# A bound on the indices of the expert gathers, and another order in the first chunk of a Mamba-2 scan

## The diff under test

Every gather of pairs 1 to 14 gets an upper bound for its indices: 512 for pair 1, so that all its rows are copied, and 511 for pairs 2 to 14, so that index 512 is out of bounds, is no error, and its place in `xb` keeps what the buffer held. The gather of the loop stays as it was. In the first chunk of the scan, ScalarE does the second group of differences after two SiLUs instead of ahead of them, and VectorE scales the first two groups of chunk 1 between the second and the third group of weights of chunk 0.

```diff
-                pool.indirect_dma_start(xb[:, pr % 2, :], None, h_rows, bass.IndirectOffsetOnAxis(idx_all[:, pr:pr + 1], 0)) \
-                    .then_inc(xb_loaded[pr % 2], 16)
+                pool.indirect_dma_start(xb[:, pr % 2, :], None, h_rows, bass.IndirectOffsetOnAxis(idx_all[:, pr:pr + 1], 0),
+                                        bounds_check=T - 1 if pr >= 2 else T, oob_is_err=False).then_inc(xb_loaded[pr % 2], 16)
...
             gaps(0, 0)
-            gaps(0, 1)
             conv_silu(22)
             conv_silu(23)
+            gaps(0, 1)
             act.drain()
             exps(0, 0)
             exps(0, 1)
...
             dve.drain()
-            for g in range(M2_G):
-                weights(0, g)
+            weights(0, 0)
+            weights(0, 1)
+            times_dt(1, 0)
+            times_dt(1, 1)
+            weights(0, 2)
+            weights(0, 3)
             for c in range(M2_NC):
                 more = c + 1 < M2_NC
                 if more:
                     dve.drain()
                     mask_cb(c + 1)
-                    times_dt(c + 1, 0)
-                    times_dt(c + 1, 1)
+                    if c:
+                        times_dt(c + 1, 0)
+                        times_dt(c + 1, 1)
                     add_y(c, 0)
```

## The program it belongs to

```python
# experts: every token goes to TOP_K = 2 of 32 experts; an empty place is token t, a row of zeros
h_pad = jnp.concatenate([h, jnp.zeros((1, d), h.dtype)], axis=0)
xb = h_pad[tok]
y = (jax.nn.silu(xb @ w_gate[e]) * (xb @ w_up[e])) @ w_down[e]
out = jnp.zeros((t + 1, d), ys.dtype).at[buf_tok].add(ys.reshape(-1, d))

# Mamba-2: chunks of 128 tokens, 4 groups of 8 heads
xdt = xs * dt[..., None]
l_mat = jnp.exp(_segsum(a_dt))
cb = jnp.einsum('bclgn,bcsgn->bcgls', c_in, b_in)
y_diag = jnp.einsum('bcgls,bgrcls,bcsgrp->bclgrp', cb, l_mat, xdt)
decay_states = jnp.exp(a_cs[..., -1:] - a_cs)
states = jnp.einsum('bclgn,bgrcl,bclgrp->bcgrpn', b_in, decay_states, xdt)
y_off = jnp.einsum('bclgn,bcgrpn,bgrcl->bclgrp', c_in, prev, jnp.exp(a_cs))
```

## The kernel as it stood

| | |
|---|---|
| time, median of 3 runs | 2352.12 us (2350.67 to 2356.09) |
| profiled execution: its time, its span | 2357.93 us, 2356.2 us |
| mean granted clock of TensorE | 0.949 |
| busy: PE, PEld, DVE, ACT, POOL | 2100.0, 1390.3, 1123.4, 674.1, 162.5 us |
| DMA | 459.19 MB, mean 195 GB/s |
| chain that ended last | PE 68%, DMA 14%, DVE 6%, issue 4%, ACT 3% |

### One profiled run, no edit

How to read it: one execution, slowest core, us unless ns; L and a number is a source line. 1 busy time by engine, 2 the same in 40 slices (tenths; PEclk the granted TensorE clock), 3 DMA queues, 4 the chain that set the end, 5 groups by cost and what they waited for, 6 DMA issues and landing times.

```text
span 2356.2 us, 23658 instructions
## 1 busy us (share of the span) xinstructions
PE 2100.0 (89%) x9320; PEld 1390.3 (59%) x9320; DVE 1123.4 (48%) x1607; ACT 674.1 (29%) x1029; POOL 162.5 (7%) x172
## 2 busy tenths in 40 slices
PE   6999997987777778889899999899769898999998
PEld 2544443322222226667688888777557676888886
DVE  1866853120111106894465555577684464433434
ACT  3123422110100105313232232243573432322321
POOL 0011101023000023000000000000120000000000
PEclk8999998999999988989899999999889998999999
DMA  9746565999999994212344544223432222232321
GB/s 390 276 143 223 201 263 179 403 428 427 428 427 426 429 402 152 81 63 72 125 163 150 186 169 160 101 90 125 144 108 90 72 90 71 93 104 89 107 90 54
DMA packets 119377, 459.19 MB, mean 195 GB/s; under 512 B 8020, under 2 KB 17272, under 8 KB 104056
## 3 DMA queue, kind: packets, MB, share of 16 engines
q1 hardware_dynamic: 92856, 369.85, 41.3%
q0 software_dynamic: 21312, 79.73, 9.6%
q10 hardware_dynamic: 5120, 8.39, 1.0%
HBM read 436.88 MB, written 21.06 MB: 194 GB/s over the span
## 4 chain that ended last, share of the span: by engine, by line
PE 68%; DMA 14%; DVE 6%; issue 4%; ACT 3%; DVEq 2%; POOLq 1%; POOL 1%; SPq 0%; PEldq 0%; ACTq 0%; PEld 0%
PE PS L739 14%; PE PS L742 14%; PE PS L743 14%; DMA work<-in_w_gu 7%; PE PS L825 5%; DMA ring<-in_w_gu 3%; PE PS L1111 3%; PE PS L1130 2%; DMA work<-in_ada_w_2T 2%; PE PS L954 2%; PE PS L1239 2%; PE PS L759 2%; PE PS L762 2%; PE PS L763 2%; POOLq L623 1%
## 5 line engine op out<-in xcount | busy, mean ns | idle before, releaser
L743 PE MATMUL PS<-work_f32r,work_f32r 128*128 128x512 f32 x1440 | 562.6, 391 | 0.0
L739 PE MATMUL PS<-work_f32r,work_f32r 128*128 128x512 f32 x768 | 301.2, 392 | 8.0 <-DVE work_f32r L2802 8.0
L2076 DVE TENSOR_TENSOR ring_f32r<-ring,work_f32r 128x2048 fp32r<-128x2048 f32 x100 | 228.0, 2290 | 165.8 <-ACT work_f32r L1497 165.6
L743 PEld LDWEIGHTS PS<-work_f32r,work_f32r 128*128 128x128 f32 x1440 | 271.8, 189 | 56.5
L742 PE MATMUL PS<-work_f32r,ring_f32r 128*128 128x512 f32 x768 | 300.5, 391 | 0.0
L1497 ACT ACTIVATE work_f32r<-ring 128x2048 fp32r<-128x2048 f32 x100 | 189.9, 1910 | 315.2 <-DMA ring<-in_mlp_w 246.3
L739 PE MATMUL PS<-h_f32r,work_f32r 128*128 128x512 f32 x672 | 264.2, 393 | 4.0 <-DVE norm_buf L2788 4.0
L742 PE MATMUL PS<-h_f32r,ring_f32r 128*128 128x512 f32 x672 | 262.3, 390 | 0.0
L1111 PE MATMUL PS<-work 128*64 128x512 f32 x752 | 186.6, 646 | 65.0 <-DMA work<-in_w_gu 60.6
L2369 DVE TENSOR_TENSOR work<-work,PS 128x256 f32<-128x256 f32 x32 | 13.5, 422 | 337.2 <-ACT work L1709 337.2
L739 PEld LDWEIGHTS PS<-work_f32r,work_f32r 128*128 128x128 f32 x768 | 145.3, 189 | 38.5 <-issue 8.6
(11 more groups left out here) (414 smaller groups left out, 2794.3 us busy)
## 6 DMA issues: line engine op xcount, KB each, us to landing
work<-in_w_gu SPq DMA_DIRECT2D x47, 2048.0 KB, 23.7
ring<-in_mlp_w SPq DMA_DIRECT2D x64, 1024.0 KB, 5.3
work<-in_w_dn SPq DMA_DIRECT2D x24, 2048.0 KB, 28.0
ring<-in_w_gu SPq DMA_DIRECT2D x16, 2048.0 KB, 23.5
work<-in_ada_w_2T POOLq DMA_DIRECT2D x48, 512.0 KB, 3.9
work<-in_ada_w_2T POOLq DMA_DIRECT2D x16, 1536.0 KB, 6.9
ring<-in_m_w_in SPq DMA_DIRECT2D x20, 1024.0 KB, 5.1
work<-in_w_adaT POOLq DMA_DIRECT2D x8, 2048.0 KB, 10.1
```

Source lines behind the costliest of these rows:

```text
L739: mm = nc.tensor.matmul(PS[:, bank + k, :], f32r(w_of), f32r(hi(c)), start=first and c == 0, stop=False)
L743: mm = nc.tensor.matmul(PS[:, bank + k, :], f32r(w_of), f32r(lo(c)), start=False, stop=last and c == 3)
L2076: tt(f32r(ring[:, s, at, :]), ring[:, s, at, :], f32r(tiles[s][:, at, :]), ALU.subtract).then_inc(w_split, 1)
```

## A guess before measuring

The prediction took the expert stage as paced by full DMA engines moving weights, and the scan by TensorE's waits. 2352.1 - 7 (gathers) - 4 (scan) = 2341 us, range 2335 to 2351.

## On the chip

New time over old: 0.9958, so close to no change.

| | before | after |
|---|---|---|
| time, median of 20 runs each | 2352.48 us (2347.5 to 2357.01) | 2342.23 us (2338.77 to 2350.4) |
| profiled execution: its time, its span | 2357.93 us, 2356.2 us | 2343.23 us, 2341.5 us |
| mean granted clock of TensorE | 0.949 | 0.954 |
| DMA | 459.19 MB | 455.81 MB |

The ratio after to before is 0.9958, with a 95% interval of 0.9949 to 0.9966, so the change saves about 9.9 us (2352.48 x 0.0042), where 11 were forecast. The two profiled executions are 14.7 us apart, so not all of their difference is the change's. The next groups take it apart.

What follows compares the result with a forecast made beforehand.

Steps and rivals of the forecast that it cites:

- The bytes that the gathers leave out: Expert stage: 13 bounded gathers skip 3.4 MB of empty places, 8.0 us at 426 GB/s; counted as 7 us.
- The doubt whether left-out places fall evenly on the 16 engines: Expert-stage gathers: if an engine serves neighbouring partitions, the fullest saves little; 7 us counted instead of 8.0.
- The scan: Mamba-2 stage, first chunk reordered: about 4 us remain saved, and later chunks keep them.
- The limit that the forecast named: Scan: chunk 1's mask still comes at 1693.90 behind the last weights; the first state product moves from 1699 to about 1695.
- The first products within the chunk: Scan, chunk 0: they end near 1691 instead of 1699, as chunk 1's dt products no longer stand behind the last weights.
- Who earns the scan's gain: Mamba-2 stage: ScalarE's order costs nothing and turns B and C some 2 us sooner; the gain is on VectorE.
- The strongest way to a slower kernel: Gather descriptors slower to build or land, about 1 us at 13 pairs, no traffic saved: 2361 us; chance of slower 0.04.

## Afterwards

### Why the prediction was nearly right, and where it was not

The change did two things: it gave 13 gathers of token rows an index bound, so that empty places move nothing, and it reordered ScalarE and VectorE in the first chunk of a Mamba-2 scan. The forecast was 2341 us, 11 less than before; measured were 2342.23 us, ratio 0.9958 (0.9949 to 0.9966), 9.9 us less. The main cause is the traffic: about 7 us by the profiles, 6.4 us by the runs with this edit alone, come from 3.37 MB that the DMA engines no longer move in a stage that they bound. The rest, about 4 us, is the scan's.

**The bytes that the gathers leave out, forecast 7 us: cause and size right, the last microsecond by luck.** The forecast took 64 empty places of 4 KB in each of 13 gathers, 3.4 MB, 8.0 us at 426 GB/s, and held back 1 us in case the left-out places were uneven over the engines. The profile counts 824 packets that shrank, 3.37 MB. With the bound alone the kernel is 6.4 us faster (0.9973, 0.9959 to 0.9986), and the part of the expert stage from the turn of pair 1 to the last issue of down weights is 427.6 us; in five traces that leave nothing out it is 433.5 to 435.0. The DMA share is 1.01 before and after, which is why a byte that isn't moved is time. The traffic as the cause is shown from three sides: with the checked form of the gather and all bytes moved the stretch is 434.6 us; with empty places that copy rows of their own the kernel takes the same time as before (0.9998, 0.9988 to 1.0008); and with nearly all places left out, twice the bytes, it gains 15.3 us (0.9935, 0.9914 to 0.9956) and the stretch is 15.0 us shorter. These lengths are good to about 1 us, so why the gain is 6.9 and not 7.9 us stays open.

**The doubt whether left-out places fall evenly on the 16 engines: unfounded.** If an engine served neighbouring partitions, the fullest would have kept its bytes, and the gain would have been small. It was 6.9 us of the 7.9 that 3.37 MB take at 427 GB/s, and the second 3.43 MB gave 8.1 us. No trace here names the engine of a place. The Trainium skill (DMA: Bandwidth & Descriptors, The descriptor swizzle) lists for one 1 MiB transfer to 128 partitions that an engine writes four partitions and the four that lie 32 higher; if a gather of 128 rows follows that rule, which no run here shows, an expert with 32 tokens in 64 places puts four filled and four empty places on each of its engines, and that agrees with the gain that was measured.

**The scan, forecast 4 us: the size right.** From the sums' first transpose to the first matmul of the next projection the stretch went from 103.1 to 99.3 us. The scan's order alone gave 99.3 us too, and the kernel with it 0.998 (0.9969 to 0.999), 4.7 us. The limit that the forecast named is the one that held: the mask of chunk 1 still stands behind the last weights, at 21.8 us into the stretch before and 21.9 after, and the first state product waits 2.28 us for it; it moved by 4.2 us. The first products within the chunk ended 6.6 us sooner, not the 8 that the forecast gave them: they started 5.7 us sooner, and took 1.09 us where they had taken 1.98.

**Who earns the scan's gain: the step that failed.** The prediction said that ScalarE's order costs nothing and that "the gain is on VectorE". With VectorE's order alone the stretch is 101.0 us, so it saves 2.1 us against the trace of before and 2.5 us against the mean of all five traces with both old orders (103.5); ScalarE's order brings the other 1.7 us. I had seen that B and C would be turned some 2 us sooner and given it no value, since nothing further along was waiting for them. Indeed the mask of chunk 1 and the first state product start no earlier for it. What differs is how fast TensorE runs from there on: the state product's two matmuls took 2.04 us at a granted clock of 0.56 in that window with VectorE's order alone, and 1.10 us at 0.90 with both. ScalarE's next differences, which wait for the products behind them, then started 1.1 us later, and the next chunk 1.2 us later. The clock as the reason is read from one trace with VectorE's order alone and two with both, and wasn't isolated; which of TensorE's waits brings its slow spell there isn't shown.

**The strongest way to a slower kernel**, gathers that are dearer to build and land late: a gather costs GpSimd 988 ns instead of 938, and lands 11.1 us after its issue instead of 11.3 (medians).

The forecast sum of 11 us lies within the interval of the measured gain (8.0 to 12.0 us by the ratio). The single profiled executions are 14.7 us apart, and some 4 of these are no part of the change: 1.5 us at the last experts, whose matmuls ran at a clock of 0.52 before and 1.00 after, and 3 us in the part behind them, where the one execution before was slower than the seven others.

### What to carry to other kernels

In a stage whose DMA share is at 1, count every byte of every queue: padding that a small gather copies costs the big stream its size over the pace, and an index bound takes it out, provided that what the buffer holds there is finite and nobody reads its results. Where an engine waits on another, look for work of the next chunk that is ready and put it into the wait. Compare lengths between two landmarks, not moments of the span: here pair 1 was turned up to 11 us earlier or later in kernels that are the same up to there or nearly so.

### What the runs showed of the hardware that was not expected

- A place that is out of bounds still leaves a packet: 119377 packets with and without the bound, with 824 more under 512 B. With nearly all places left out, 1662 more are under 512 B. The gathers' queue with 0.55 MB (7% of its bytes of before) still had a share of 0.6% (13% of its 4.8%).
- The first gather lands late in some executions. In front of it stand a scatter of 4-byte indices and a reload of them, and weight tiles stream at the same time. The reload was issued between 401.5 and 410.1 us, and TensorE waited 1.31 to 9.91 us for pair 1, in kernels that are the same up to there or differ only in the bound or the first indices; with the bound alone the stage began 7 us earlier than before and lost all of it in this wait (9.22 us). The DMA engines have a gap behind such a wait (188 GB/s in one fortieth of the stretch, about 427 in most others), and it isn't made up: from the turn of pair 0 to the last issue of down weights it took 458.4 us there, and 451.4 us with the same bound and a wait of 2.65 us. That can account for several us between executions of one kernel, but each kernel has only one trace here, so it isn't shown.
